# Shared down products moved into the experts' block, table loads into the routing's blocks, down weights in packets of 8 KB, second row buffer cleared by GpSimd

### What does this kernel compute?

```python
def swiglu(x, w_gate, w_up, w_down):
    return (jax.nn.silu(x @ w_gate) * (x @ w_up)) @ w_down

def moe_ffn(h, router_w, router_b, w_gate, w_up, w_down, sh_gate, sh_up, sh_down):
    scores = jax.nn.sigmoid(h @ router_w)
    ...            # top 4 of 8 groups of experts, then the top 6 experts of a token
    gates = gates / jnp.sum(gates, axis=-1, keepdims=True) * ROUTED_SCALE
    ...            # rows sorted by expert, in blocks
    yb = lax.map(lambda a: swiglu(a[0], w_gate[a[1]], w_up[a[1]], w_down[a[1]]), (xb, block_e))
    routed = zeros.at[row_tok].add(yb * row_gate[:, None])
    shared = swiglu(h, sh_gate, sh_up, sh_down)
    return routed + shared
```

### What does the change do?

In the first layer the four shared down products and the copies of their results move from the mixer's block to the start of the experts' block; the buffer of hidden values moves into the last quarter of the shared output. VectorE's counts and gates are put between the shared hidden products. In both layers SyncE loads the table at the end of the routing, and the experts' block loads only the table of the next pass. In the second layer GpSimd clears the row buffer at the routing's start in place of VectorE in the experts' block. The down weights are loaded with rows 2p and 2p+1 in partition p (8 KB in one piece) where it was p and 128+p; to match, the gate and up products read their columns with a stride of two.

```diff
-        shh = apad_flat[:, 0:1024].rearrange("p (f n) -> p f n", f=2)
+        shh = r.shh
@@ mixer_and_route, sync
                 expert_load(sp, m, io, r, 2, 2)
+                sp.wait_ge(tabled, 16 * TOPK * TT)
+                sp.dma_start(r.table[:], m.TAB.rearrange("(b p e) c -> b p e c", p=P, e=NE)[0]).then_inc(r.table_in, 16)
                 sp.wait_ge(sh_gu, 8)
                 expert_load(sp, m, io, r, SHARED, SHARED, (0, 1))
-                sp.wait_ge(sh_y, TT)
-                expert_load(sp, m, io, r, SHARED, SHARED, (2,))
@@ mixer_and_route, tensor
-                for t in range(TT):
-                    shared_down(t)
-                pe.wait_ge(sh_out, TT)
@@ mixer_and_route, scalar
-                for t in range(TT):
-                    act.wait_ge(sh_y, t + 1)
-                    act.activation(r.shared[:, t * D:(t + 1) * D], bank2(m, 2 * (t % 2)), ACT.Copy).then_inc(sh_out, 1)
@@ mixer_and_route, vector
-                for n in range(4):
-                    shared_hidden(n)
...
+                shared_hidden(0)
+                counts()
+                shared_hidden(1)
+                gates()
+                shared_hidden(2)
+                shared_hidden(3)
@@ expert_load
-            sp.dma_start(wd(m, s), io["moe_w_down"][r.layer, e].rearrange("(k p) n -> p k n", p=P)).then_inc(r.d_in[s], 16)
+            sp.dma_start(wd(m, s), io["moe_w_down"][r.layer, e].rearrange("(p k) n -> p k n", p=P)).then_inc(r.d_in[s], 16)
@@ route, sync
+                sp.wait_ge(tabled, 16 * TOPK * nt)
+                sp.dma_start(r.table[:], m.TAB.rearrange("(b p e) c -> b p e c", p=P, e=NE)[0]).then_inc(r.table_in, 16)
@@ route, gpsimd
                 pool.memset(keep[:], 1.0).then_inc(keep_step, 1)
+                pool.memset(r.xg[:], 0.0).then_inc(r.cleared, 1)
@@ experts
     def up_bank(s):
-        return m.ps[:, 2 + s % 2, :].rearrange("p (g n) -> p g n", g=2)
+        return m.ps[:, 2 + s % 2, :].rearrange("p (g j n) -> p g j n", g=2, j=2)
     def up_weights(s, k):
-        return m.W[:, s, 0:4096].rearrange("p (g k n) -> p g k n", g=2, k=KC)[:, :, k, :]
+        return m.W[:, s, 0:4096].rearrange("p (g k n j) -> p g k j n", g=2, k=KC, j=2)[:, :, k, :, :]
@@ experts, sync
+        else:
+            sp.wait_ge(sh_y, nt)
+            expert_load(sp, m, io, r, SHARED, SHARED, (2,))
@@ experts, tensor
+        for t in range(nt if nt > 2 else 0):
+            if t >= 2:
+                pe.wait_ge(sh_out, t - 1)
+            for n in range(2):
+                for f in range(2):
+                    mm = pe.matmul(m.ps[:, 4 + 2 * (t % 2) + n, :], r.shh[:, f, t * P:(t + 1) * P], wd(m, SHARED)[:, f, n * 512:n * 512 + 512], start=(f == 0), stop=(f == 1))
+            mm.then_inc(sh_y, 1)
...
-                        mm = pe.matmul(up_bank(s)[j * SMALL:(j + 1) * SMALL, :, 0:P], xT[:, s % 2, k, 0:SMALL], up_weights(s, k)[:, :, j * P:(j + 1) * P],
+                        mm = pe.matmul(up_bank(s)[j * SMALL:(j + 1) * SMALL, :, 0, :], xT[:, s % 2, k, 0:SMALL], up_weights(s, k)[:, :, j, :],
...
             up(0, 0, None)
+            if nt > 2:
+                pe.wait_ge(sh_out, nt)
@@ experts, vector
-        dve.memset(xg[:], 0.0).then_inc(r.cleared, 1)
+        if nt > 2:
+            dve.memset(xg[:], 0.0).then_inc(r.cleared, 1)
@@ experts, scalar
+        for t in range(nt if nt > 2 else 0):
+            act.wait_ge(sh_y, t + 1)
+            act.activation(r.shared[:, t * D:(t + 1) * D], bank2(m, 4 + 2 * (t % 2)), ACT.Copy).then_inc(sh_out, 1)
...
-            act.wait_ge(pass_done, b + 1)
-            act.dma_start(table[:], m.TAB.rearrange("(b p e) c -> b p e c", p=P, e=NE)[b]).then_inc(table_in, 16)
             gate(0, 0)
...
+            act.wait_ge(pass_done, b + 2)
+            act.dma_start(table[:], m.TAB.rearrange("(b p e) c -> b p e c", p=P, e=NE)[(b + 1) % 4]).then_inc(table_in, 16)
+            act.wait_ge(table_in, b * 16 + 32)
@@ build
+        r.shh = r.shared[:, 3 * D:4 * D].rearrange("p (f n) -> p f n", f=2)
```

More of the change, by code:

```diff
@@ L560, in mixer_and_route @@
         ones_done, empty_done, filled, chain, row_ready, tabled = (s(f"rt_{n}") for n in ("ones", "empty", "filled", "chain", "row_ready", "tabled"))
-        sh_gu, sh_s, sh_c, sh_h, sh_y, sh_out = (s(f"rt_{n}") for n in ("sh_gu", "sh_s", "sh_c", "sh_h", "sh_y", "sh_out"))
+        sh_gu, sh_s, sh_c, sh_h = (s(f"rt_{n}") for n in ("sh_gu", "sh_s", "sh_c", "sh_h"))
         router, shared = shared_weights(m, io, 0)
@@ L816, in shared_up @@
                     mm.then_inc(sh_gu, 1)
[L818 to L825, removed]
                 pe.wait_ge(x_done, TT - 1)
@@ L1108, in _ @@
                 select(TT - 1)
-                for n in range(4):
-                    shared_hidden(n)
[L1112 to L1131, removed]
+                def gates():
+                    dve.wait_ge(x_std, TT)
+                    link(dve.tensor_tensor(G4, sc, sel, ALU.mult))
+                    link(dve.tensor_reduce(v6, G4, AX.X, ALU.add))
+                    link(dve.reciprocal(need4, v6))
+                    for t in range(TT):
+                        last = dve.tensor_scalar(G4[:, t, :], G4[:, t, :], need4[:, t:t + 1], RSCALE, ALU.mult, ALU.mult)
+                    link(last)
+                    dve.wait_ge(row_ready, TT)
+                    for k in range(TOPK):
+                        last = dve.scalar_tensor_tensor(pick4[:, k], rank, float(k + 1), G4, ALU.is_equal, ALU.mult)
+                    link(last)
+                    link(dve.tensor_reduce(r.gk[:, :, 0:TOPK].rearrange("p t k -> p k t"), pick4, AX.X, ALU.add))
@@ new lines, in counts @@
+                def counts():
+                    dve.wait_ge(count_done, 1)
+                    link(dve.tensor_copy(cnt, m.ps[0:1, 5, 0:NE]))
+                    link(dve.tensor_copy(r.counts[:], cnt))
+                    link(dve.tensor_reduce(mxc, cnt, AX.X, ALU.max))
+                    for i in range(4):
+                        link(dve.tensor_scalar(ge[:, i:i + 1], mxc, float(P * i) if i else -1.0, None, ALU.is_gt))
+                    link(dve.tensor_reduce(npf, ge, AX.X, ALU.add))
+                    link(dve.tensor_copy(r.passes[:, 0:1], npf))
@@ L1407, in moe_memory @@
     r.cleared = m.sem(f"{L}_cleared")
-    r.sems = (r.hf_done, r.y_done, r.gu_done, r.x_turned, r.y_out, r.h_turned, r.h_out, *r.gu_in, *r.d_in, r.pass_done, r.all_scattered, r.cleared)
+    r.table = sb("table", [P, NE, 2], I32)
+    r.table_in = m.sem(f"{L}_table_in")
+    r.sh_y = m.sem(f"{L}_shared_y")
+    r.sems = (r.table_in, r.sh_y, r.hf_done, r.y_done, r.gu_done, r.x_turned, r.y_out, r.h_turned, r.h_out, *r.gu_in, *r.d_in, r.pass_done, r.all_scattered, r.cleared)
     return r
@@ L1704, in sb @@
         return ctx.enter_context(nc.sbuf_tensor(f"{L}e_{name}", shape, dt))
-    table = sb("table", [P, NE, 2], I32)
+    table = r.table
     ig, isc = sb("ig", [P, UNROLL], I32), sb("isc", [P, UNROLL], I32)
@@ L1724, in experts @@
     dve_steps = q(f"{L}e_dve_steps")
-    table_in = q(f"{L}e_table_in")
+    table_in = r.table_in
+    sh_y, sh_out = r.sh_y, q(f"{L}e_sh_out")
     GI = NE // UNROLL
```

### What did one profiled run look like?

One profiled execution on the slowest core, in us unless ns is written; L12 is line 12 of the kernel. 1 busy time (PEld: TensorE's weight loads), 2 busy tenths in 40 slices (PEclk: granted clock), 3 DMA queues, 4 the chain that ended last, 5 costly groups with the idle time before them and its releaser, 6 DMA issues. The chain is left out here.

```text
span 1882.4 us, 27680 instructions
## 1 busy us (share of the span) xinstructions
PE 1486.1 (79%) x7171; PEld 727.7 (39%) x7172; DVE 905.8 (48%) x1947; ACT 436.7 (23%) x890; POOL 357.3 (19%) x595
## 2 busy tenths in 40 slices
PE   5998888597988777878837998864877777877783
PEld 2334336343433333333313564542433333333331
DVE  1796255465654444454527025534644444444454
ACT  3022232122112222212214104520222222222222
POOL 0020024122222222222200000003322222222211
PEclk9999998798998888888968999987988998989997
DMA  9848745399999999999869200045999999999995
GB/s 352 316 158 299 265 154 216 108 374 384 380 373 367 393 386 380 359 374 380 336 244 358 89 0 23 1 157 226 382 393 400 405 392 387 369 392 393 378 358 188
DMA packets 124614, 559.50 MB, mean 297 GB/s; under 512 B 20688, under 2 KB 22016, under 8 KB 85134
## 3 DMA queue, kind: packets, MB, share of 16 engines
q1 hardware_dynamic: 102934, 515.40, 71.5%
q0 software_dynamic: 19200, 37.90, 6.1%
q10 hardware_dynamic: 2424, 5.53, 0.8%
HBM read 543.44 MB, written 32.10 MB: 306 GB/s over the span
## 5 line engine op out<-in xcount | busy, mean ns | idle before, releaser
L1761 PE MATMUL ps<-W,moe_xT 128*64 128x256 f32 x1984 | 281.6, 433 | 124.9 <-issue 109.8
L1761 PE MATMUL ps<-W,att_qT 128*64 128x256 f32 x1632 | 229.3, 430 | 90.6 <-issue 54.5
L1841 DVE STREAM_TRANSPOSE att_qT<-att_v 32x256 f32<-32x256 f32 x616 | 268.1, 435 | 62.2 <-issue 46.9
L1841 DVE STREAM_TRANSPOSE moe_xT<-moe_xg 32x256 f32<-32x256 f32 x528 | 229.7, 435 | 64.7 <-issue 50.8
L1761 PEld LDWEIGHTS ps<-W,moe_xT 128*64 128x64 f32 x1984 | 151.9, 153 | 255.7 <-issue 212.9
L1761 PEld LDWEIGHTS ps<-W,att_qT 128*64 128x64 f32 x1632 | 124.0, 152 | 195.8 <-issue 160.1
L1859 DVE TENSOR_TENSOR att_tmp<-att_tmp,ps 128x256 f32<-128x256 f32 x64 | 27.0, 421 | 242.2 <-ACT att_tmp L1881 241.9
L1859 DVE TENSOR_TENSOR moe_hf<-moe_sl,ps 128x256 f32<-128x256 f32 x64 | 27.0, 421 | 227.6 <-ACT moe_sl L1881 227.5
L1764 PE MATMUL ps<-W,att_qT 128*128 128x512 f32 x208 | 110.0, 678 | 29.0 <-issue 19.8
L1809 PE MATMUL ps<-W,moe_hfT 128*64 128x512 f32 x496 | 118.7, 600 | 3.0 <-issue 3.0
L1809 PE MATMUL ps<-W,att_pdT 128*64 128x512 f32 x408 | 96.9, 595 | 0.1
(11 more groups left out here) (347 smaller groups left out, 1664.7 us busy)
## 6 DMA issues: line engine op xcount, KB each, us to landing
W<-in_moe_w_gate SPq DMA_DIRECT2D x128, 1024.0 KB, 14.6
W<-in_moe_w_up SPq DMA_DIRECT2D x128, 1024.0 KB, 25.5
W<-in_moe_w_down SPq DMA_DIRECT2D x128, 1024.0 KB, 21.2
W<-in_ada_w SPq DMA_DIRECT2D x48, 1024.0 KB, 6.6
W<-in_da_w_qkv SPq DMA_DIRECT2D x6, 2048.0 KB, 10.3
W<-y_scratch SPq DMA_DIRECT2D x12, 1024.0 KB, 15.0
W<-in_cf_w_in SPq DMA_DIRECT2D x3, 2048.0 KB, 23.3
W<-y_scratch SPq DMA_DIRECT2D x12, 512.0 KB, 5.4
```

What stands on the lines that cost most here:

```text
L1761: mm = pe.matmul(up_bank(s)[j * SMALL:(j + 1) * SMALL, :, 0:P], xT[:, s % 2, k, 0:SMALL], up_weights(s, k)[:, :, j * P:(j + 1) * P], start ...
L1841: last = dve.transpose(xT[p * BLK:(p + 1) * BLK, s % 2, :, t * BLK:(t + 1) * BLK], xg[t * BLK:(t + 1) * BLK, s, :].rearrange("t (k p) -> t ...
```

### How fast was the old version?

| | |
|---|---|
| median of 3 runs | 1885.21 us (1884.27 to 1885.49) |
| the profiled execution | 1884.13 us, its span 1882.4 us |
| busy: PE, DVE, ACT, POOL | 1486.1, 905.8, 436.7, 357.3 us |
| mean granted TensorE clock | 0.899 of full speed |
| DMA | 559.50 MB, mean 297 GB/s, 124614 packets, 85134 of them under 8 KB |
| loads of expert weights | 3 x 128, 1 MB each; issue to landing 14.6 (gate), 25.5 (up), 21.2 us (down) |

### Did it help?

The edit saved 1.2% of the run time.

The changed kernel takes 1861.56 us (median of 4 runs, 1859.25 to 1864.64) where the kernel before takes 1885.35 us: ratio 0.9876, 95% interval 0.9863 to 0.989, so 23.8 us less. Run again later as a yardstick, it took 1859.50 us against 1886.05 us, ratio 0.9861 (0.9846 to 0.9876). The forecast was 1862 us.

A forecast was written before the change was run, and what follows sets the result against it. The prediction took the DMA engines to bound both expert stages (busy share 1.00). Its terms, 14 + 3.7 + 6, made about 24 us, of which it took 23: 1862 us, range 1851 to 1872.

The forecast's parts named there:

- First layer, 12.5 us for the block's earlier end: First layer's turn to the experts: first expert starts about 12.5 us earlier, plus 1 to 1.5 us from the clock; term 14 us.
- The block can end soon after the up products: First layer, mixer's block: it ends soon after the shared up products, some 12.5 us earlier, gates fitting into DVE's waits.
- TensorE kept busy: First layer, before the first expert: TensorE, kept busy, should not fall to a low granted clock; 1 to 1.5 us more.
- Second layer, 3.7 us: Second layer's first gather: with rows cleared and table loaded in the routing, it starts near 1296.5, not 1300.18; term 3.7 us.
- Packets of 8 KB: Down weight loads in both expert stages: 8 KB packets move 2% faster on a third of some 1,090 us; 6 us.
- The strongest way to the other side: Experts' up products: strided reads slow matmuls by half, 4.5 to 6.8 us per expert; time near 1,940 us; slower 0.06.
- The table load at a pass's end costs nothing: End of a pass: the new table load waits beside the row loads and should cost nothing.

### Why was the prediction right in its sum, and where steps of it missed?

The main cause of the gain is the place of the first layer's shared down products. With these alone put back, the changed kernel took 1872.79 us in place of 1859.50: 13.3 us of the 23.8 to 26.6 us that were gained. Before, they stood between the shared up products and the end of the block; the experts' first gather, whose way to the first product is 15.75 us long (block start, clear, gather, transposition), could begin only behind them. Now they run inside that stretch. As both expert stages are held by the DMA engines (share 1.00 before and after), the start of the weight stream moves and the end of the stage moves with it.

Point by point:

- *First layer, 12.5 us for the block's earlier end and 1 to 1.5 us for the clock, together 14 us.* 13.3 us by the times. By the traces the stretch from the load for expert 3 to that for expert 4 shrank from 38.73 to 24.46 us in the first pair, 14.3 us, and to 25.90 us in a second profile of the changed kernel, 12.8 us. With the products put back and the early table load and the regrouped gates kept, that stretch was 38.83 us, so these two bring nothing by themselves. The move needs the regrouping, though, by an estimate from the trace of the kernel before: there VectorE's gates and counts ended 8.9 us behind the last up product, and with them left there the clear could start no sooner than 11.5 us behind it, where it now starts 4.5 to 6.2 us behind it. No run moved the products alone.
- *The block can end soon after the up products.* Here the forecast had the wrong wait. In all five profiles with the products moved the clear at the experts' start comes 7.35 us behind the end of GpSimd's last scatter into the table, however long the up products took (11.8 to 13.5 us). Where they ended early, TensorE stood idle for 5.3 us at the turn of the blocks in place of 3.6. The clear came 11.4 to 13.1 us sooner behind the last up product than in the kernel before (17.58 us), around the forecast's 12.5. What in the chain behind the scatters takes the 7.35 us stays open; in the second layer, with VectorE's clear put back, it was 3.57 us.
- *TensorE kept busy, so no low granted clock just before the first expert: 1 to 1.5 us.* The size came out, the way there in part. TensorE does idle between the blocks, 3.64 us, which the forecast left out. The granted clock was then 0.50 (1.2 GHz) for the first 5 us of the shared down products, which took 16.82 us where they had taken 13.90. They had room for it. In the kernel before, the first expert started 4.58 us behind the first transposition of its rows, and in three more profiles in which TensorE stood waiting it was 4.58 us too; by that the rows are due at 356.66 us (352.08 plus 4.58), and the first product runs at 356.75. So the low clock cost 0.1 us at most. The first expert ran at the full clock, from its start to the load it releases 4.1 us (356.75 to 360.85) against 5.6 us (366.82 to 372.42): 1.5 us won. The Trainium skill, "TensorE: Matmul & The Clock Gate", section "What's actually happening", has an idle engine at 1.2 GHz and a busy one at 2.4 GHz; the trace agrees, with 0.50 behind the idle turn of the blocks and 1.00 once the products had run for a while.
- *Second layer, 3.7 us.* 4.4 us by the times with the clear alone put back (from two chips), 3.6 to 4.1 us by the stretch from the routing's start to expert 4's load (58.44 to between 54.81 and 54.37 us). The mechanism was right; the new limit is the table, whose load is issued at 1279.67 us and releases the gather at 1282.08 us.
- *Packets of 8 KB, about 6 us in a range of 0 to 11.* 8.7 us with both parts of it (the packets and the strided reads) undone in the changed kernel, 7.7 us with them alone in the kernel before; the packets without the stride, between two kernels with plain reads, 10.5 us (1868.18 and 1857.72). The term was under-sized. It rested on a difference of 2% between two short windows, 421 and 414 GB/s per full share; the steady stretch shows less of a difference in rate (390 to 392 or 394 GB/s) but some 1,090 us of it. The Trainium skill, "DMA: Bandwidth & Descriptors", section "Why small descriptors are slow (HBM only)", names a fixed cost of some 3 cycles per packet beside one cycle for 32 bytes; by that, as an estimate, 4 KB cost 131 cycles where half of an 8 KB packet costs 129.5, 1.2% on a third of 1,090 us, about 4 us. The sign agrees, the measured 7.7 to 10.5 us are two to two and a half times as much.
- *The strongest way to the other side, reads with a stride of two that slow TensorE by a half.* They slow it by 4% in the up products (2.03 us in place of 1.95 us for 16 of them), far from the point where TensorE would pass the DMA engines. In a steady stretch of 460 us its busy time rose from 359.1 to 364.2 us with the same packets and the same clock, some 1.3 us of it for eight more products in the records. With plain reads, in a kernel whose hidden values meet the wrong rows of the down weights but whose work is the same, it took 1857.72 us in place of 1859.50, a difference that the runs don't separate from none.
- *The table load at a pass's end costs nothing.* Not isolated. From the qkv load to the second layer's routing it was 317.48 us before and 313.9 to 317.5 us after, so no cost shows.

The parts taken one at a time come to 13.3 + 4.4 + 7.7 or 8.7, 25 to 26 us, and the whole measured 23.8 and 26.6 us in two series: they add up, so these three parts depend little on one another.

Two traces alone would have misled on the packets: by the first pair the first layer's stage was only 2.7 us shorter and the second's 0.7 us. Over all profiles the stages with 4 KB are 569.6 and 522.5 us, those with 8 KB and the stride 565.4 and 520.0 us on average, together 6.6 us.

### What carries over to other kernels?

Where a stream of loads bounds a stage, ask what starts the stream, and move work that nothing there waits for out from between; the best place for it is the stretch in which its engine waits for the first data. Before counting on a high clock, look for the engine's idle time at the turn of the blocks: the work moved there takes the low clock on itself (16.8 us in place of 13.9 here), which costs nothing only while its stretch has room. When one wait is taken away, name the next one: here the scatters into the table, with which in the first layer the block's end now keeps step, and in the second layer the table's load, issued only 2.4 us ahead of the gather. And before calling a part of a change idle because it brings nothing alone, look in the trace whether another part needs it.

### What did the runs show of the hardware?

A packet of a DMA costs time of its own even at 4 KB: 16,384 packets fewer for the same 515.53 MB took 6 to 13 us off the queue's time on 16 engines, on average 10 us or, as an estimate, some 10 ns each, and 8 to 10 us off the kernel. Float32 products that read their moving columns with a stride of 8 bytes ran about 4% longer (2.03 against 1.95 us for 16). The Trainium skill, "SBUF — State Buffer", section "Door 1: The DMA port swizzle (why `[64,N]` ≈ `[32,N]`)", says that lines are 16 bytes and that accesses with two or more hits to a line have full bandwidth; a stride of 8 bytes has two, so by that it should have been free, and the measured 4% decides. The granted clock of a kernel's first 47 us can differ between executions of the same code (0.78 once, 0.93 in every other profile).
